# Second layer's first modulation products moved into the first layer's feed-forward, with ten buffers for the first layer's, and products taken bank by bank

## What was changed

1. In the first layer, the 16 first items are loaded into a ring of ten buffers of their own (AS0), each with its semaphore, and the layer's vectors are loaded ahead of them.
2. The second layer's 16 first items are loaded and multiplied in pairs 1 to 8 of the first layer's feed-forward, one in each down item, through two buffers (AS1). Each product goes to spare columns of PSUM bank 3, and VectorE adds it to an accumulator (R1). In pair 9 the sums are transposed into MOD; the bias is added when the second layer begins.
3. The second layer then begins with the statistics, and its ring starts with items of w_in.
4. The loops over pairs of the first layer are written out instead of running as loops, on all engines but GpSimd.
5. `three` issues the three matmuls of one bank one after the other, and then those of the other bank.

```diff
+NATTADA = NADA - 8 * ADA_A
+NRAW = NATTADA + NW
+NAS = 10
...
+def staged(x):
+
+    return 8 * (x % 2) + x // 2
+
+
+def staged_at(i, e):
+
+    return (2 * i - 4 + e,) if 2 <= i <= 8 and e in (2, 3) else ()
...
+            def stage_ada(x):
+
+                if x >= 2:
+                    sp.wait_ge(aw_used, 8 * ADA_A + x - 1)
+                else:
+                    sp.wait_ge(w_used, SPL + NPROJ + NOUT)
+                sp.dma_start(AS1[:, x % 2, :], ada_src(1, staged(x))).then_inc(aw_in[x % 2], 16)
...
+                if l == 0:
+                    vectors()
+                    for x in range(8 * ADA_A):
+                        if x >= NAS:
+                            sp.wait_ge(aw_used, x - NAS + 1)
+                        sp.dma_start(AS0[:, x % NAS, :], ada_src(0, x)).then_inc(as_in[x % NAS], 16)
...
+            def ada_products(k, out, rows, first, last):
+
+                for g in range(4):
+                    ins = mm(out[32 * g:32 * g + 32, :], CT[:, k, :], rows[:, 256 * g:256 * (g + 1)], first, last)
+                return ins
...
                 mhi, mlo = moving
-                for stat, mov, st, sp_ in ((W_hi, mhi, first, False), (W_hi, mlo, False, False),
-                                           (W_lo, mhi, False, last)):
-                    for out, piece in zip(outs, pieces(mov)):
-                        ins = mm(out, stat[:, w, cols:cols + P], piece, st, sp_)
+                for x, out in enumerate(outs):
+                    for stat, mov, st, sp_ in ((W_hi, mhi, first, False), (W_hi, mlo, False, False),
+                                               (W_lo, mhi, False, last)):
+                        ins = mm(out, stat[:, w, cols:cols + P], pieces(mov)[x], st, sp_)
                 return ins
...
+                vector_rows()
+                if l == 0:
+                    for x in range(8 * ADA_A):
+                        pe.wait_ge(as_in[x % NAS], 16 * (x // NAS + 1))
+                        ada_products(x % 8, PS[:, x // 8, 0:256], AS0[:, x % NAS, :],
+                                     x % 8 == 0, x % 8 == 7).then_inc(aw_used, 1)
+                        if x == 10:
+                            statistics(0)
+                            ada_rows(0, PS[:, 2, :]).then_inc(ada_tr, 1)
+                        if x == 13:
+                            spread_roots(0)
+                    ada_rows(1, PS[:, 4, :]).then_inc(ada_tr, 1)
+                else:
+                    statistics(l * 2)
+                    spread_roots(l * 2)
...
                     for t in range(4):
                         free(t)
+                        if t == 1 and ahead(i) and i <= 8:
+                            x = 2 * (i - 1) + q
+                            pe.wait_ge(aw_in[x % 2], 16 * (x // 2 + 1))
+                            ada_products(x // 2, PS[:, 3, 256:512], AS1[:, x % 2, :], True, True).then_inc(aw_used, 1)
+                        if t == 1 and ahead(i) and i == 9:
+                            pe.wait_ge(ada_acc, 15 + q)
+                            rows_of(PS[:, 3, 256:512], R1[:, q, :]).then_inc(ada_tr, 1)
...
+                        if t == 1 and ahead(i) and i <= 8:
+                            acc, row = R1[:, q, :], PS[:, 3, 256:512]
+                            if i == 1:
+                                copy(acc, row).then_inc(ada_acc, 1)
+                            else:
+                                dve.wait_ge(ada_acc, 2 * (i - 2) + q + 1)
+                                v.tensor_tensor(acc, row, acc, ALU.add).then_inc(ada_acc, 1)
...
+                dve.wait_ge(mod_raw, (l + 1) * ADA_A)
+                bias = VT[:, 0:16].rearrange("p (t o) -> p t o", o=1).to_broadcast([P, 16, 2])
+                v.tensor_tensor(MOD[:, 0:16, :], MOD[:, 0:16, :], bias, ALU.add).then_inc(mod_ok, 1)
```

More of the change, by code:

```diff
@@ L57 @@
 NW = NPROJ + NOUT + NFF
-NRAW = NADA + NW
+NATTADA = NADA - 8 * ADA_A
+NRAW = NATTADA + NW
+NAS = 10
 RAW, SPL = 3, 2
@@ L69, in raw_of_split @@
 def raw_of_split(s):
-    if s == 0:
-        return 8 * ADA_A - 2
-    return 8 * ADA_A + s if s < NPROJ else NADA + s
+    return s if s < NPROJ else NATTADA + s
 def raw_of_ada(a):
-    if a < 8 * ADA_A:
-        return a if a < 8 * ADA_A - 2 else a + 1
-    return NPROJ + a
+    return NPROJ + a - 8 * ADA_A
 def halves_of(r):
@@ L86, in halves_of, with ring @@
     return 4 if kind == "w" and NPROJ <= n < NPROJ + NOUT and n % 2 == 0 else 1
+def ring(l, r):
+    return (l * NRAW + r) % RAW
 def landed(l, r):
-    return 16 * (l * sum(halves_of(x) for x in range(r % RAW, NRAW, RAW))
-                 + sum(halves_of(x) for x in range(r % RAW, r + 1, RAW)))
+    n = l * NRAW + r
+    return 16 * sum(halves_of(x % NRAW) for x in range(n % RAW, n + 1, RAW))
 RAW_KIND = {}
@@ L97 @@
     RAW_KIND[raw_of_split(_s)] = ("w", _s)
-for _a in range(NADA):
+for _a in range(8 * ADA_A, NADA):
     RAW_KIND[raw_of_ada(_a)] = ("ada", _a)
-assert sorted(RAW_KIND) == list(range(NRAW)) and NRAW % RAW == 0 and NW % SPL == 0
+assert sorted(RAW_KIND) == list(range(NRAW)) and NW % SPL == 0
+def staged(x):
+    return 8 * (x % 2) + x // 2
+def staged_at(i, e):
+    return (2 * i - 4 + e,) if 2 <= i <= 8 and e in (2, 3) else ()
 HEADS = 12
@@ L392, in backbone_program @@
         DN = sb("DN", [P, KT, T], F32, a)
+        AS1 = sb("AS1", [P, 2, D], F32, a)
+        R1 = sb("R1", [P, 2, 256], F32, a)
         a.close()
@@ L398, in backbone_program @@
         FR = sb("FR", [KT, P], F32, a)
+        AS0 = sb("AS0", [P, NAS, D], F32, a)
         a.close()
@@ L409, in backbone_program @@
         x_in = [sem(f"x_in{i}") for i in range(TT)]
+        as_in = [sem(f"as_in{i}") for i in range(NAS)]
+        aw_in = [sem(f"aw_in{i}") for i in range(2)]
+        aw_used, ada_acc = sem("aw_used"), sem("ada_acc")
         vec_in, att_in, u_free = sem("vec_in"), sem("att_in"), sem("u_free")
@@ L414, in backbone_program @@
         v_tr, v_ev = sem("v_tr"), sem("v_ev")
-        ada_mm, ada_ev, ada_tr, mod_ok = sem("ada_mm"), sem("ada_ev"), sem("ada_tr"), sem("mod_ok")
+        ada_mm, ada_ev, ada_tr, mod_ok, mod_raw = (sem(n) for n in ("ada_mm", "ada_ev", "ada_tr", "mod_ok", "mod_raw"))
         w_hi, w_lo, w_used = sem("w_hi"), sem("w_lo"), sem("w_used")
@@ L630, in load_raw @@
             def load_raw(l, r, src):
-                dst = RW[:, r % RAW, 0:src.shape[1] * src.shape[2]]
-                sp.dma_start(dst.rearrange("p (k n) -> p k n", n=src.shape[2]), src).then_inc(raw_in[r % RAW], 16)
+                dst = RW[:, ring(l, r), 0:src.shape[1] * src.shape[2]]
+                sp.dma_start(dst.rearrange("p (k n) -> p k n", n=src.shape[2]), src).then_inc(raw_in[ring(l, r)], 16)
             def slot_free(l, r):
@@ L649, in down_src, with ada_src @@
                 return v.rearrange("a (k p) n -> p (a k) n", p=P)
+            def ada_src(l, a):
+                sc, k = divmod(a, 8)
+                return w_ada[l, P * k:P * (k + 1), D * sc:D * (sc + 1)]
+            def stage_ada(x):
[4 more added lines that the diff above has]
+                sp.dma_start(AS1[:, x % 2, :], ada_src(1, staged(x))).then_inc(aw_in[x % 2], 16)
             for l in range(DEPTH):
@@ L687, in _ @@
                 att = attention_small()
-                for r in range(NADA + NPROJ + NOUT):
+                if l == 0:
[4 more added lines that the diff above has]
+                        sp.dma_start(AS0[:, x % NAS, :], ada_src(0, x)).then_inc(as_in[x % NAS], 16)
+                for r in range(NATTADA + NPROJ + NOUT):
                     kind, n = RAW_KIND[r]
@@ L706, in _ @@
                             rows = w_out[l, r0:r0 + P, 256 * ch:256 * (ch + 1)]
-                            dst = RW[HD * a:HD * (a + 1), r % RAW, 512 * g:512 * (g + 1)]
+                            dst = RW[HD * a:HD * (a + 1), ring(l, r), 512 * g:512 * (g + 1)]
                             sp.dma_start(dst.rearrange("p (j c) -> p j c", j=2),
-                                         rows.rearrange("(j n) c -> n j c", j=2)).then_inc(raw_in[r % RAW], 16)
+                                         rows.rearrange("(j n) c -> n j c", j=2)).then_inc(
+                                raw_in[ring(l, r)], 16)
                     else:
                         load_raw(l, r, src)
-                    if r == RAW - 1:
+                    if l and r == RAW - 1:
                         vectors()
-                    if r == 8 * ADA_A:
+                    if r == RAW:
                         sp.wait_ge(x_mid, l * KT + 1)
-                    if 8 * ADA_A <= r < 8 * ADA_A + NATT // 4:
+                    if RAW <= r < RAW + NATT // 4:
                         for x in range(4):
-                            small(*att[4 * (r - 8 * ADA_A) + x], att_in)
-                    if r == 8 * ADA_A + NPROJ + 3:
+                            small(*att[4 * (r - RAW) + x], att_in)
+                    if r == NPROJ + 3:
                         sp.wait_ge(head_in, l + 1)
@@ L735, in _, with pair_loads @@
```

(125 more changed lines are left out.)

29 lines of the change are left out of this document (15 added, 14 removed).

## What the kernel has to compute

```python
def layer(x, cond, lp, ...):
    mod = (silu(cond) @ lp['w_ada'] + lp['b_ada'])[:, None, :]      # w_ada: 1024 x 6144, two conditions
    sh1, sc1, g1, sh2, sc2, g2 = split(mod, 6)
    h = rmsnorm(x, lp['norm1']) * (1 + sc1) + sh1
    proj = h @ lp['w_in']
    ...                                                             # short conv, three attentions
    x = x + g1 * (y @ lp['w_out'])
    h = rmsnorm(x, lp['norm2']) * (1 + sc2) + sh2
    u = conv3(h @ lp['w_up'], lp['conv_ff'])
    ua, ub = split(u, 2)
    return x + g2 * ((silu(ua) * ub) @ lp['w_down'])                # inner width 2816
```

## Baseline

| what | value |
| --- | --- |
| time, median of 3 (range) | 1838.01 us (1837.15 to 1839.8) |
| time of the profiled execution | 1835.75 us |
| its span | 1833.9 us |
| TensorE busy | 1700.2 us, 93% of the span |
| VectorE, ScalarE, GpSimd busy | 1054.6, 601.3, 540.4 us |
| TensorE busy in 0 to 40 us | 24.83 us, granted clock 0.79 |
| TensorE busy in 425 to 900 us (first feed-forward) | 465.65 us, granted clock 0.99 |
| TensorE busy in 900 to 940 us (start of the second layer) | 25.93 us, granted clock 0.67 |
| feed-forward products, 384 and 256 columns in turn | 39 pairs in 11.49 us (861.10 to 872.59) |
| projection products, 352 columns, three in one bank | 32 in 5.16 us (974.76 to 979.92) |
| projection products, 256 columns, three in one bank | 56 in 6.55 us (71.78 to 78.33) |

### Profiler output for the unedited kernel

One profiled execution on the slowest core, in us unless ns is written; L12 is line 12 of the kernel. 1 busy time (PEld: TensorE's weight loads), 2 busy tenths in 40 slices (PEclk: granted clock), 3 DMA queues, 4 the chain that ended last, 5 costly groups with the idle time before them and its releaser, 6 DMA issues.

```text
span 1833.9 us, 30914 instructions
## 1 busy us (share of the span) xinstructions
PE 1700.2 (93%) x12182; PEld 1544.3 (84%) x12182; DVE 1054.6 (58%) x1671; ACT 601.3 (33%) x1095; POOL 540.4 (29%) x293
## 2 busy tenths in 40 slices
PE   5899998997999999999879989899799999999994
PEld 3898555696999999999769965569799999999994
DVE  3356445336766666666832844542576666666666
ACT  1521544425322222222242234452433232222223
POOL 0344001131434343434224420112233434333430
PEclk7999999998999999999979989999899999999997
DMA  7421641021222222222362235301112222222211
GB/s 275 124 70 48 181 150 47 24 72 44 70 81 69 80 69 80 69 75 74 106 194 70 70 121 153 114 20 49 48 58 81 69 80 69 80 69 80 69 46 58
DMA packets 151753, 156.06 MB, mean 85 GB/s; under 512 B 8136, under 2 KB 126452, under 8 KB 151668
## 3 DMA queue, kind: packets, MB, share of 16 engines
q1 hardware_dynamic: 151668, 154.87, 27.9%
HBM read 151.54 MB, written 3.31 MB: 84 GB/s over the span
## 4 chain that ended last, share of the span: by engine, by line
PE 61%; issue 20%; POOL 8%; ACT 5%; DMA 3%; DVE 3%; POOLq 0%; ACTq 0%; DVEq 0%; SPq 0%
PE PS L1049 56%; POOL W_lo L770 8%; PE PS L1053 5%; ACT HF L844 2%; DMA RW<-in_w_ada_dram 1%; DMA RW<-in_w_in_dram 1%; ACT PT L816 1%; ACT PR L933 1%; ACT H_hi L816 0%; DVE DN L1785 0%; DMA XIN<-in_x_sample_dram 0%; ACT W_hi L816 0%; DVE RW L1703 0%; DVE H_lo L1504 0%; DVE XN L1497 0%
## 5 line engine op out<-in xcount | busy, mean ns | idle before, releaser
L770 POOL TENSOR_TENSOR W_lo<-RW,W_hi 128x1024 fp32r<-128x1024 f32 x180 | 480.2, 2668 | 989.4 <-ACT W_hi L816 989.4
L1049 PE MATMUL PS<-H_hi,W_hi 128*128 128x384 f32 x1856 | 429.2, 312 | 19.6 <-DVE H_lo L1504 14.0
L1049 PE MATMUL PS<-H_hi,W_lo 128*128 128x384 f32 x1856 | 428.0, 312 | 0.0
L1049 PE MATMUL PS<-H_lo,W_hi 128*128 128x384 f32 x1856 | 427.9, 312 | 0.0
L1049 PEld LDWEIGHTS PS<-H_hi,W_hi 128*128 128x128 f32 x1856 | 287.5, 190 | 25.0 <-issue 15.1
L1049 PEld LDWEIGHTS PS<-H_hi,W_lo 128*128 128x128 f32 x1856 | 289.0, 191 | 0.0
L1049 PEld LDWEIGHTS PS<-H_lo,W_hi 128*128 128x128 f32 x1856 | 288.6, 190 | 0.0
L816 ACT ACTIVATE W_hi<-RW 128x1024 fp32r<-128x1024 f32 x180 | 192.7, 1071 | 213.3 <-PE PS L1049 187.5
L1757 DVE TENSOR_SCALAR CF<-U,VT 128x644 f32<-128x644 f32 x88 | 48.9, 555 | 254.6 <-ACT U L816 254.3
L1762 DVE SCALAR_TENSOR_TENSOR CF<-U,VT,CF 128x644 f32<-128x644 f32 x88 | 185.7, 2111 | 12.0 <-DVE CF L1759 2.7
L1049 PE MATMUL PS<-G_hi,W_hi 128*128 128x384 f32 x704 | 160.5, 309 | 3.9 <-DVE G_lo L1772 3.9
(11 more groups left out here) (177 smaller groups left out, 1937.1 us busy)
## 6 DMA issues: line engine op xcount, KB each, us to landing
RW<-in_w_ada_dram SPq DMA_DIRECT2D x96, 512.0 KB, 4.0
RW<-in_w_up_dram SPq DMA_DIRECT2D x88, 512.0 KB, 3.7
RW<-in_w_down_dram SPq DMA_DIRECT2D x44, 512.0 KB, 3.5
RW<-in_w_in_dram SPq DMA_DIRECT2D x28, 512.0 KB, 3.7
RW<-in_w_out_dram SPq DMA_DIRECT2D x32, 128.0 KB, 2.9
RW<-in_w_out_dram SPq DMA_DIRECT2D x8, 512.0 KB, 3.4
RW<-in_w_in_dram SPq DMA_DIRECT2D x4, 704.0 KB, 5.3
out_dram<-OUT SPq DMA_DIRECT2D x5, 512.0 KB, 4.2
```

The costliest lines, as they stand in the source:

```text
L770: nc.gpsimd.tensor_tensor(W_lo[:, slot, 0:width], RW[:, raw, 0:width], W_hi[:, slot, 0:width].bitcast(F32), ALU.subtract).then_inc(w_lo, 1)
L1049: return nc.tensor.matmul(out, lhsT, rhs, start=start, stop=stop, skip_group_check=True)
```

## Forecast, written ahead of the run

The prediction took TensorE, busy 93% of the span, to bound the kernel. Its terms summed as 1838 - 13 - 6 + 11 - 4 = 1826 us, range 1815 to 1836.

## On the chip

New time over old: 0.9955, so close to no change.

The changed kernel takes 1830.69 us (median of six runs, 1830.09 to 1831.52). The kernel before took 1839.14 us (median of six, 1837.15 to 1841.37). The ratio is 0.9955, with a 95% interval of 0.9942 to 0.9968, so the change gains about 0.45%, 8.5 us.

A forecast was written before the change was run, and what follows sets the result against it.

The forecast's parts named there:

- Start of the first layer: First layer's start: ten buffers keep the DMA engines full, the last item lands perhaps 6 us earlier; gain 6 us.
- Start of the second layer: Second layer's start: with the modulation already in MOD, TensorE starts near 929, 13 us earlier.
- the 1.1 us taken for the five small DG operations: Second layer's start: 1.1 us within about 9 us of statistics, root, spreading and normalising behind the sum of squares.
- Cost in the feed-forward: First feed-forward, bound by TensorE: 16 items enter at 0.7 us each, costing 11 us.
- Bank by bank: Pairs of 384- and 256-column matmuls: 293 ns against 295 in turn, 1 ns taken for each of 3840, 4 us gained.

## Afterwards

### Why the prediction was right on the direction and a few microseconds too hopeful

The time went from 1839.1 to 1830.7 us. The main cause is the ring of ten buffers for the first layer's modulation items. With three buffers in their place and everything else of the change kept, the kernel took 1840.1 us, all of the gain gone. With the second layer's items put back to that layer's start and the ten buffers kept, it took 1829.3 us, all of the gain still there. Moving the second layer's items gains nothing: what it saves in the gap between the layers it pays in the feed-forward.

The forecast was 1826 us: 13 us gained at the second layer's start, 6 at the first, 4 by the bank order, 11 paid in the feed-forward.

- **Start of the first layer: 6 us forecast, 7.9 measured, right in kind.** It was read from a DMA share of 0.81 before, with the last item multiplied at 44.55 us and the projection at 50.26. Between 10 and 30 us the loads went from 288 to 397 GB/s. They went so far ahead that the last wait for one ended at 27.68 us. Behind that, TensorE does what is queued between the items, and from the last transposes to the projection it takes 4.15 us, where before it took 4.12. In the kernel with three buffers the projection started at 51.26 us.
- **Start of the second layer: 13 us forecast, 11.5 measured.** The step that missed is the 1.1 us taken for the five small DG operations, which spread the norm's roots. They took 3.14 us. With its weights there early, GpSimd subtracts the first W_lo (924.87 to 927.21 us) at the very time that VectorE wants to write DG from 924.94 on. With GpSimd made to wait, DG took 1.07 us and the distance from the sum of squares to the projection fell from 13.8 to 11.7 us. The Trainium skill states it in SBUF — State Buffer, section Who interferes with whom: VectorE and GpSimd share a pair of ports, a tensor_scalar in a two-port mode takes it, and whichever is second is blocked for the whole instruction. With that rule the trace agrees: W_lo had started 0.07 us before, and one of the five DG operations took 2.35 us, as long as the W_lo, where the shortest took 0.27.
- **Cost in the feed-forward: 0.7 us an item and 11 us forecast, 0.77 us and 12.3 measured.** Seven passes of the loop with 14 items took 308.30 us, and 297.57 without the items' matmuls. The term was right in kind and 1.3 us short, and two transposes that it left out cost another 0.5 us. An item fills TensorE for about 0.6 us at full clock, and the next product starts about when it ends. The Trainium skill says in TensorEngine Tiling (Array Packing), section Key Properties, that a change of tiling mode drains TensorE. The trace agrees in part: four items in a row take 1.96 us at full clock (16.59 to 18.55 us), of which the last takes 0.64, so from one item to the next it is 0.44 us, and an item between 128-wide products costs 0.77. The 0.3 us more are an estimate of what two changes cost; an item differs from its neighbours in the shape and also in the number format, plain against rounded, and no run tells the two apart.
- **Bank by bank: 4 us forecast, nothing measured.** This is the step that failed outright. It was extrapolated from same-bank steps of 352 and 256 columns to 293 ns for a pair, against 295 in turn. The difference of 2 ns was no more than the error of the extrapolation, and multiplied by 3840 it looked like a term. With only the old order put back the kernel took 1830.5 us against 1830.7. In the traces eight passes of the second feed-forward took 340.05 us bank by bank and 339.46 us in turn, so the sign was wrong as well, if it is anything.
- **The whole feed-forward and the whole time.** The first feed-forward grew by 13.4 us and not by 11: 12.3 for the items, 0.5 for the transposes and about 0.6 for the bank order. Writing the loops out costs nothing that shows, as a pass without items takes 42.51 us in the first layer, where it is written out, and in the second, where it is a loop. By spans the two traces differ by 5.0 us and by medians the kernels differ by 8.5. The traced execution of the kernel before was 3.4 us faster than its median, and what the others spend there stays open. One thing that comes and goes is the clock: behind the same wait of 1.9 us TensorE was granted half the clock (1.2 and not 2.4 GHz) for some 3 us in some traces, at a cost of 1.5 us, and full clock in others. Whether that is what sets the traced execution apart is not shown.

By the traces, the move made the gap 10.6 us shorter (24.52 against 35.09 us with the items put back) and cost 12.8 us of TensorE's time. The kernel with the items put back was 1.4 us the faster by medians, with ranges that overlap. That near balance stood in the forecast already, as 13 against 11, but the forecast did not draw from it that the moved items are the part of the change that could be left out.

That the total came out within 5 us of the forecast is in part luck. Three terms were too hopeful (4 us for the bank order, 1.5 at the second layer's start, 1.8 in the feed-forward) and one was too careful, by 1.9 us at the first start, and these cancel in part.

### What to carry to other kernels

Moving work from a stretch where an engine waits into one where it is busy pays only if the wait that it leaves is longer than the work is there. Here 16 items left a gap 10.6 to 11.5 us shorter and cost 12.8 us where they went. Where a start streams weights through a few buffers and the DMA engines are not busy all the time, as at 0.8 here, try more buffers first: here they cost the busy engine nothing. Where an operation now comes early on another engine, look at what it runs beside. And before a difference of two long stretches is divided by a count, compare the granted clock in both: 1.5 us of half clock made an item look like 0.67 us where it costs 0.77.

### What the runs showed of the hardware

- A ring of three buffers of 512 KB gave 277 and 288 GB/s between 10 and 30 us, a ring of ten 397 GB/s.
- One GpSimd subtraction of 128x1024 beside five small VectorE operations made them take 3.14 us instead of 1.07. One of the five took 2.35 us.
- A small product of eight 32-wide matmuls costs 0.77 us between 128-wide ones, and 0.44 us behind another such product, both at full clock.
- Matmuls of 384 and 256 columns take nearly the same time whether they go to two banks in turn or three to one: 339.46 and 340.05 us for eight passes of the loop.
- Behind the same wait of 1.9 us TensorE was granted 1.00 of its clock in one kernel and 0.52 in another over the next three microseconds. It cost 1.5 us.
